# A hybrid retention, mLSTM and expert layer: rounded products first, a split activation, and earlier table loads

### Which function is being tuned?

```python
def hybrid_layer(x, ...):                                # x: 512 + 64 tokens of 1024
    proj = rmsnorm(x, norm1_g) @ w_in                    # q, k, v, gates of both branches
    y_r = head_norm(retention_chunked(rope(q_r), rope(k_r), v_r)) * silu(g_r)
    xc = silu(causal_conv(x_m, s_conv, conv_w, conv_b))
    q_m, k_m = xc @ w_mq * DH ** -0.5, xc @ w_mk         # by head
    h_m = head_norm(mlstm_chunked(q_m, k_m, v_m, i_pre, logf)) * sigmoid(o_m)
    merged = sigmoid(gate_r) * (y_r @ w_br) + sigmoid(gate_m) * (h_m @ w_bm)
    x = x + merged @ w_out
    return x + peer(rmsnorm(x, norm2_g), w_pq, sub_keys1, sub_keys2, expert_u, expert_v)

def peer(xn, ...):
    # 8 heads, top 16 of 128 x 128 product keys for every token and head
    return sum(g * gelu(expert_u[idx] . xn) * expert_v[idx])
y = rmsnorm(hybrid_layer(x), norm_f_g)
```

### What was edited?

It does four things. In every unit but a group's last, TensorE waits for hi alone, issues the hi*hi products of all tiles, then waits for lo and issues the other two; in a group's last unit nothing changes. In the first projection the hi of the first two weight units is written before the wait for the transposed input. The convolution's SiLU is cut in four parts of two channel blocks, put behind units of the value groups and the first output group. And one-element activations (one column in places) are put ahead of waits, with the function that comes next: Sqrt at the start, in the first merge's norm and before the last norm, Exp and Sqrt in the mLSTM block.

```diff
@@ SplitProducts.multiply (Merge.multiply alike)
+        for u in range(self.U - 1):
+            pe.wait_ge(self.hi, self.U * g + (u + 1))
+            for j in groups:
                 if u == 0:
                     free(j)
+                products(u, j, ((0, 0),))
+            pe.wait_ge(self.lo, self.U * g + (u + 1))
+            for j in groups:
+                ins = products(u, j, ((0, 1), (1, 0)))
+            ins.then_inc(self.steps, 1)
+        pe.wait_ge(self.lo, self.U * g + self.U)
+        for j in groups:
+            products(self.U - 1, j, ((0, 0), (0, 1), (1, 0))).then_inc(self.steps, 1)
@@ norm_and_retention_projection, scalar
+            act.wait_ge(warm_in, 1)
+            act.activation(warm, warm, ACT.Sqrt)
             for c in range(NT):
...
+            for u in range(2):
+                act.wait_ge(split.arrived[u], 16)
+                act.activation(split.ws[:, u, 0], split.unit(0, u), ACT.Copy)
             act.wait_ge(kept, 2 * NT)
-            for u in range(U):
+            for u in range(2):
+                k = slice(u * split.UK, (u + 1) * split.UK)
+                act.activation(split.xs[:, 0, k, :], xnT[:, k, :], ACT.Copy).then_inc(split.hi, 1)
+            for u in range(2, U):
                 split.split_hi(act, 0, u, True, xnT)
@@ mlstm_projection
+    silu_at = [(XG, U - 1), (XG + 1, 1), (XG + 1, U - 1), (XG + 2, 1)]
...
-                    if u == 0 and g == NG - 1:
-                        act.wait_ge(conv, 1)
-                        act.activation(xcT.rearrange("p k t -> p (k t)"), xcT.rearrange("p k t -> p (k t)"), ACT.Silu).then_inc(act_out, 1)
+                    if (g, u) in silu_at:
+                        some = xcT[:, EH * silu_at.index((g, u)):EH * (silu_at.index((g, u)) + 1), :].rearrange("p k t -> p (k t)")
+                        act.wait_ge(conv, EH * (silu_at.index((g, u)) + 1))
+                        act.activation(some, some, ACT.Silu).then_inc(act_out, 1)
@@ mlstm, scalar
+                act.activation(warm[0:1], T["ident"][0:1, 0:1], ACT.Exp)
                 act.wait_ge(S["expo"], FRONT.index(c) + 1)
...
+                act.activation(warm[0:1], T["ident"][0:1, 0:1], ACT.Sqrt)
                 act.wait_ge(S["var"], BACK.index(c) + 1)
@@ Merge.scalar, in the norm
+                    if s == 0 and not self.lead:
+                        act.activation(self.ms[:, NT - 1, :], self.ident[:, 0:1], ACT.Sqrt)
@@ experts, scalar
+            act.activation(warm, T["ident"][:, 0:1], ACT.Sqrt)
             norm_root(NT - 1)
```

More of the change, by code:

```diff
@@ L268, in multiply, with products @@
     def multiply(self, pe, g, bank, token_major, free, tiles=NT):
[L271 to L274, removed]
+        def products(u, j, passes):
+            for kk in range(self.UK):
+                k = u * self.UK + kk
+                for xp, wp in passes:
+                    flags = dict(start=k == 0 and xp + wp == 0, stop=k == KD - 1 and xp == 1)
+                    w = self.ws[:, u % 2, wp, kk]
+                    if token_major:
+                        ins = pe.matmul(bank[j][0:rows(j), :], self.xs[:, xp, k, j * P:j * P + rows(j)], w, **flags)
+                    else:
+                        for half in range(2):
+                            ins = pe.matmul(bank[2 * j + half][:, 0:HALF_TOK], w[:, j * P:(j + 1) * P],
+                                            self.xs[:, xp, k, half * HALF_TOK:(half + 1) * HALF_TOK], **flags)
+            return ins
@@ L275, in multiply @@
+        groups = range(tiles if token_major else GRP // P)
+        for u in range(self.U - 1):
+            pe.wait_ge(self.hi, self.U * g + (u + 1))
+            for j in groups:
                 if u == 0:
                     free(j)
[L277 to L291, removed]
+                products(u, j, ((0, 0),))
[6 more added lines that the diff above has]
+            products(self.U - 1, j, ((0, 0), (0, 1), (1, 0))).then_inc(self.steps, 1)
@@ L423, in norm_and_retention_projection @@
     ms = A.take(NT, 1)
+    warm = A.take(1)
     part = A.take(4, 2 * H, DK // 2)
@@ L433, in norm_and_retention_projection @@
     squares, roots, normed = sem("p1_squares"), sem("p1_roots"), sem("p1_normed")
-    turned, kept = sem("p1_turned"), sem("p1_kept")
+    turned, kept, warm_in = sem("p1_turned"), sem("p1_kept"), sem("p1_warm")
     copied, own, pool_own = sem("p1_copied"), sem("p1_own"), sem("p1_pool_own")
@@ L514, in scale @@
                 dve.tensor_scalar(x[0:n, c, :], x[0:n, c, :], ms[0:n, c, :], None, ALU.mult).then_inc(normed, 1)
+            dve.memset(warm, 1.0).then_inc(warm_in, 1)
             scale(0)
@@ L937, in mlstm_projection @@
     EH = DH // P
+    silu_at = [(XG, U - 1), (XG + 1, 1), (XG + 1, U - 1), (XG + 2, 1)]
+    assert KD == EH * len(silu_at) and XG == 2
     sums = bank[7][:, HALF_TOK:HALF_TOK + NT * H]
@@ L1050, in convolve @@
                             ins = dve.scalar_tensor_tensor(out=out, in0=src, scalar=w, in1=out, op0=ALU.mult, op1=ALU.add)
-                    if j == KD - 1 and i == CW - 1:
+                    if i == CW - 1 and src.shape != out_p.shape:
                         ins.then_inc(conv, 1)
@@ L1124, in _ @@
                 ins.then_inc(tail_turned, 1)
-            pe.wait_ge(act_out, 1)
             pe.wait_ge(wqk_in, 32)
             for h in range(H):
+                pe.wait_ge(act_out, h + 1)
                 for s, kept in ((0, q_kept), (1, k_kept)):
@@ L1159, in mlstm @@
     lf, a, b, m_prev, n_rows = env["prelude"]
-    m_last = A.take(2, H)
+    m_last, warm = A.take(2, H), A.take(1)
     top_, mb, u, w_prev, floor_ = A.take(H), A.take(2 * H), A.take(H), A.take(H), A.take(3, H)
@@ L2009, in turn, with products @@
             transpose_tile(pe, self.xn2[:, c, :], self.ident, self.turn_banks[i % 2], rows(c), self.turned, free_turned)
-        def multiply(g, u):
-            token_major = self.BRANCHES <= g < self.QUERIES
-            pe.wait_ge(self.lo, U * g + u + 1)
+        def products(g, u, j, passes):
+            for kk in range(self.UK):
+                k = u * self.UK + kk
+                for xp, wp in passes:
+                    flags = dict(start=k == 0 and xp + wp == 0, stop=k == KD - 1 and xp == 1)
+                    w = self.ws[:, u % 2, wp, kk]
+                    if self.BRANCHES <= g < self.QUERIES:
+                        n = rows(self.tiles[j])
+                        ins = pe.matmul(self.bank(g, j)[0:n, :], self.xs[:, xp, k, j * P:j * P + n], w, **flags)
+                    else:
+                        n = self.columns(g)
+                        ins = pe.matmul(self.bank(g, j)[:, 0:n], w[:, j * P:(j + 1) * P], self.xs[:, xp, k, 0:n], **flags)
+            return ins
+        def multiply(g, u):
+            if u == U - 1:
+                pe.wait_ge(self.lo, U * g + u + 1)
+                for j in range(self.products(g)):
+                    products(g, u, j, ((0, 0), (0, 1), (1, 0))).then_inc(self.steps, 1)
+                return
+            pe.wait_ge(self.hi, U * g + u + 1)
             for j in range(self.products(g)):
@@ L2016, in multiply @@
                     free(g, j)
[L2017 to L2031, removed]
+                products(g, u, j, ((0, 0),))
+            pe.wait_ge(self.lo, U * g + u + 1)
+            for j in range(self.products(g)):
+                ins = products(g, u, j, ((0, 1), (1, 0)))
+            ins.then_inc(self.steps, 1)
         for g in range(self.NG + 1):
@@ L2136, in experts @@
     onehot = A.take(2, TOPK, TOPK)
-    w, total = A.take(TOPK), A.take(1)
+    w, total, warm = A.take(TOPK), A.take(1), A.take(1)
     scores = A.take(NROUND, 2 * NKEY)
```

### What does the profiler show before the change?

The page is one execution under the profiler, slowest core; times in us unless marked ns, Lnnn a source line. Parts: engine busy times, 40 slices in busy tenths (PEclk is TensorE's granted clock), DMA queues, the critical chain, the costliest instruction groups (busy, mean ns, idle before and its releaser), DMA issues.

```text
span 2323.4 us, 29686 instructions
## 1 busy us (share of the span) xinstructions
PE 1804.4 (78%) x10221; PEld 986.7 (42%) x10221; DVE 1471.9 (63%) x3450; ACT 1056.6 (45%) x2706; POOL 681.1 (29%) x617
## 2 busy tenths in 40 slices
PE   7997998896985888888889777766666666666665
PEld 5775886566974555555554333331111111111110
DVE  3234362574555877766888766676666676666754
ACT  3242224454433555665545744454434344343443
POOL 0610000000001433433444334344434344343341
PEclk9998999998997999998999988897666666667666
DMA  4241421344735999999999999999999999999996
GB/s 162 77 141 54 147 73 57 114 146 146 247 118 213 414 416 414 415 415 415 403 415 415 400 418 418 418 416 415 422 421 420 417 406 421 421 418 417 412 420 272
DMA packets 168219, 741.52 MB, mean 319 GB/s; under 512 B 16017, under 2 KB 46805, under 8 KB 94216
## 3 DMA queue, kind: packets, MB, share of 16 engines
q0 software_dynamic: 82944, 604.02, 63.0%
q1 hardware_dynamic: 85128, 135.67, 17.3%
HBM read 719.55 MB, written 16.66 MB: 317 GB/s over the span
## 4 chain that ended last, share of the span: by engine, by line
DMA 40%; PE 15%; ACT 7%; DVE 6%; issue 2%; POOL 0%; ACTq 0%; POOLq 0%; DVEq 0%
DMA lower<-in_experts,upper 39%; PE bank L2499 8%; PE bank L2027 6%; DVE lower L2347 4%; ACT upper L2422 1%; ACT upper L2418 1%; ACT L2415 1%; PE bank L2024 1%; DMA upper<-in_experts,upper 1%; ACT upper L2415 1%; ACT L2401 1%; DVE upper_w_split L1906 0%; ACT upper_w_split L1821 0%; DVE lower L2362 0%; DVE upper L2347 0%
## 5 line engine op out<-in xcount | busy, mean ns | idle before, releaser
L2499 PE MATMUL bank<-lower,upper 64*64 64x512 f32 x4016 | 720.5, 804 | 338.1 <-ACT upper L2422 336.9
L2347 DVE SCALAR_TENSOR_TENSOR lower<-lower 128x1024 f32<-128x1024 f32 x502 | 614.3, 1224 | 336.4 <-DMA lower<-in_experts,upper 335.6
L2275 POOL DMA_INDIRECT lower<-in_experts,upper x502 | 549.4, 1094 | 793.1 <-PE bank L2499 763.2
L2027 PEld LDWEIGHTS bank<-upper_x_split,upper_w_split 128*128 128x128 f32 x2688 | 394.2, 202 | 188.6 <-issue 110.2
L2027 PE MATMUL bank<-upper_x_split,upper_w_split 128*128 128x320 f32 (+1 forms) x2688 | 437.1, 319 | 47.6 <-DVE upper_w_split L1906 35.5
L2499 PEld LDWEIGHTS bank<-lower,upper 64*64 64x64 f32 x4016 | 129.9, 160 | 808.7 <-ACT upper L2422 767.3
L2415 ACT ACTIVATE upper<-upper 128x1 f32<-128x1 f32 x576 | 115.6, 201 | 616.6 <-DVE lower L2347 522.4
L283 PE MATMUL bank<-upper_w_split,upper_x_split 128*128 128x512 f32 (+1 forms) x912 | 213.0, 395 | 11.2 <-DVE upper_w_split L265 11.2
L2275 POOL DMA_INDIRECT upper<-in_experts,upper x74 | 79.7, 1078 | 445.6 <-DVE upper L2329 300.1
L2422 ACT ACTIVATE upper<-lower,upper 128x64 f32<-128x64 f32 x576 | 200.4, 348 | 19.2
L2418 ACT ACTIVATE upper<-upper 128x1 f32<-128x1 f32 x576 | 169.7, 295 | 53.6 <-ACT upper L2415 0.4
(11 more groups left out here) (269 smaller groups left out, 1788.9 us busy)
## 6 DMA issues: line engine op xcount, KB each, us to landing
upper<-in_w_in SPq DMA_DIRECT2D x36, 512.0 KB, 3.6
lower<-in_w_pq SPq DMA_DIRECT2D x64, 256.0 KB, 7.6
lower<-in_w_in SPq DMA_DIRECT2D x64, 256.0 KB, 8.0
lower<-in_w_in SPq DMA_DIRECT2D x28, 512.0 KB, 3.7
upper<-in_state_C SPq DMA_DIRECT2D x8, 1024.0 KB, 8.4
out_C_s<-upper SPq DMA_DIRECT2D x16, 512.0 KB, 4.1
lower<-in_experts,upper POOLq DMA_INDIRECT x502, 16.2
lower<-in_x_prompt SPq DMA_DIRECT2D x8, 512.0 KB, 5.6
```

The lines of the kernel that those rows point to most:

```text
L2027: ins = pe.matmul(self.bank(g, j)[:, 0:n], w[:, j * P:(j + 1) * P], self.xs[:, xp, k, 0:n], **flags)
L2275: pool.indirect_dma_start(ring[place(n)], None, I["experts"], bass.IndirectOffsetOnAxis(numbers[:, g, k:k + 1], 0)).then_inc(arrived[place ...
L2347: dve.scalar_tensor_tensor(out=u, in0=u, scalar=1.0, in1=xn2[:, tile_of(g), :], op0=ALU.mult, op1=ALU.mult, accum_out=dots[:, g % 2, k:k + ...
L2499: ins = pe.matmul(sums_of(c)[i][j * QUAD:(j + 1) * QUAD, :], diag[half, n % NDIAG, :], ring[place(n)][half, D + j * GRP:D + (j + 1) * GRP] ...
```

### What were the times without the change?

| | us |
|---|---|
| median of 3 runs | 2329.05 (2328.15 to 2333.93) |
| profiled execution, its own time | 2325.39 |
| span of the profile | 2323.4 |
| TensorE matmuls busy | 1804.4 (78%) |
| VectorE busy | 1471.9 (63%) |
| ScalarE busy | 1056.6 (45%) |
| GpSimd busy | 681.1 (29%) |
| PEclk | mean granted clock 0.84 |

### What happened to the run time?

Faster: a run takes 0.94% less time than it did.

The changed kernel took 2310.72 us (median of 4 runs, 2306.5 to 2313.85), the one before 2331.49 us in the same comparison: a ratio of 0.9906, with a 95% interval from 0.9890 to 0.9922. It is about 1% faster. The forecast was 2309 us. (The 2329.05 us that the forecast set out from was the median of three of these four runs of the kernel before.)

What follows compares the result with a forecast made beforehand. Gathers fill the DMA engines from about 750 us; before that, block handovers and late operands idle a nearly full TensorE, and savings move the gathers forward whole. Terms sum to about 22 us, 20 kept: 2309 us, range 2301 to 2317 us.

Steps and rivals of the forecast that it cites:

- Nothing from the gathers: From about 750 us, expert-row gathers fill the DMA engines at 415 GB/s, so reordered products win nothing there.
- The feared disturbance of the stream: Shifted earlier work slows the long gathers: 1% over 1,570 us costs 16 us, kernel 2335 us; chance of slower 0.03.
- The first merge: First merge, 10.76 us idle at its start, mostly weights arriving: hi first, smaller waits and Sqrt table give 6 us.
- the same again at its output product: First merge's output product: issuing hi first gives another 1.9 us, as at the merge's start.
- The SiLU of the convolution: A 4.05 us SiLU leaves TensorE idle 5.24 us; in four parts it hides in ScalarE's slack: 6 us, clock kept.
- The kernel's start: First split product, 5.25 us idle before 23.05 us: earlier start, shorter Sqrt table and kept clock give 6 us together.
- TensorE starts some 3.6 us sooner: Kernel's start: with weights rounded early and only hi awaited, TensorE's first product comes some 3.6 us earlier.
- the first Sqrt table takes about 1 us less: Kernel's start: the first Sqrt table was to cost about 1 us less, part of 6 us there.
- with a shorter gap the clock should not drop: Kernel's start: TensorE's shorter idle time should leave its clock up, part of 6 us there.
- The units before the first gather: Eight short units relay ScalarE, VectorE and TensorE strictly; hiding a third of the products behind VectorE gives about 3 us.
- The mLSTM block: Its table loads already run while their operations wait, so the extra activations cost 0.5 to 1 us.
- The last table load: At the kernel's end, a 1.28 us table load on the closing chain goes away.

### Why was the prediction right?

The time is inside the range, 1.7 us from the forecast, and the mechanism is the one forecast. That the number came out so close is in part luck: the forecast kept 20 us of a sum of 22 us, and by the traces two terms of 6 us brought 3.4 and 3.8 us and one of 3 us brought 0.9 us, while a third of 6 us brought 9.1 us and the stretch of the gathers another 1.4 us.

**The main cause.** The kernel is 20.8 us faster (2331.49 to 2310.72 us) because TensorE idles less, and keeps its clock, at a few places in the 700 us before the expert gathers, so that the gathers start 16.0 us sooner, at 711.31 us instead of 727.35 us. The largest part is TensorE's order, hi*hi before the remainders are there: alone it made the kernel 9.6 us faster (2328.71 to 2319.13 us), and with it undone the changed kernel took 2318.24 us, 7.5 us more. The convolution's SiLU in four parts alone gave 7.0 us, the early table loads alone 4.7 us, and the early rounding of the first weights 1.0 to 1.2 us by the traces. As ratios, the first three are 0.0041, 0.0037 and 0.0025 and come to 0.0103, and the whole change has 0.0094: the parts add up within their intervals.

**Nothing from the gathers: right.** The forecast was that reordered products win nothing where the gathers fill the DMA engines. The stretch from the first gather to the last group of products took 1584.4 us before and 1583.0 us after. The feared disturbance of the stream did not come; all eight kernels lie between 1583.0 and 1584.7 us.

**The first merge, 6 us forecast, 9.1 us measured (141.1 to 132.0 us).** The forecast was 1.9 us at the block's first product, "the same again at its output product", 1 us in smaller waits and 1.3 us for the table. The step that was too small is the second. TensorE's order alone brought the block to 133.6 us. TensorE's idle time ahead of the output product was 3.59 us before, and its clock stood at half speed for the next 5 us; with four products put ahead of it the idle time was 2.7 us and the clock stayed full. The shorter idle time is 0.9 us; the clock is about 3 us, by TensorE's busy time in the block, 124.9 us before and 121.9 us with the order alone. The row of the idle time was read, the price of the clock behind it was not. The smaller waits gave about 2 us and the first product 1.8 us.

**The SiLU of the convolution, 6 us forecast, right, but not all of it arrived.** With its four parts alone the mLSTM projection took 137.5 us in place of 143.6 us. With the whole change it took 139.8 us, since the new order cost 2 us in the same block, which the forecast lacked altogether: TensorE came to the fourth tile of the first group before VectorE had released its bank, and waited 1.9 us. With the whole change but the old order in that one group the block took 137.75 us and the wait was gone.

**The kernel's start, 6 us forecast, 3.4 us measured** (3.1 us to the first product, 0.3 us in the block behind it). "TensorE starts some 3.6 us sooner" was right by itself: from ScalarE's first rounding of the input to the first product it was 4.76 us before and 1.21 us after, 2.6 us by the order and 1.0 us by the early rounding. Two steps failed. One is "the first Sqrt table takes about 1 us less". With the early loads alone the first product came at 23.25 us, against 23.05 us before: the input's fourth tile arrived between 9.9 and 12.3 us from one execution to the next and came behind the table in any case. The other is "with a shorter gap the clock should not drop". The idle time shrank from 5.25 to 1.71 us, and the clock was at its lower level behind it all the same: 0.72 of full speed in the first 6 us of products, against 0.64 before. In the changed kernel with TensorE's old order it had idled 4.31 us there, and its clock was full. The first 6 us of products, of the changed kernel and then of that one (window, length, busy us of TensorE, its weight loads, VectorE, ScalarE and GpSimd, then the clock, the DMA engines' share and GB/s):

```profile
19.97:25.97 6.00, 6.00 (x19) 4.66 (x20) 4.90 (x4) 1.00 (x1) 0.00 (x0) 0.72 0.52 182
```

```profile
23.36:29.36 6.00, 6.00 (x20) 4.81 (x20) 2.35 (x2) 0.00 (x0) 0.00 (x0) 1.00 0.61 175
```

So the length of the gap did not decide here whether the clock dropped.

**The units before the first gather, 3 us forecast, 0.9 us measured.** The step that was too large is that a third of the products hides behind VectorE. With TensorE's order alone it was 1.5 us. Each pair of the eight units takes 3.4 us in place of 3.85 us once they run, but with the whole change the first products ran at half clock for 5 us, where the first 5 us had 0.69 of full speed before; at nearly the same clock as before (0.68), with the order alone, the 1.5 us show.

**The mLSTM block, 0.5 to 1 us lost forecast, 1.3 us measured, for another reason.** The extra one-element activations cost nothing that can be seen: with them and the old order the block took 136.8 us, as against 137.0 us before, and without them but with the new order 138.8 us. Nor is it the new order, which doesn't touch this block's own code: two kernels that have it with the extra activations, the changed one with the old order in one group of the projection and the changed one without the early rounding, took 136.9 and 137.1 us here. What differs is at which moment of the block's first microseconds the clock falls.

**The last table load, 1.28 us: right**, 8.28 to 7.00 us from the last products to the last store.

### What carries over to other kernels?

When an operand comes in two halves from two engines in a row, issue what needs only the first half first, and look at the places where a stage begins: the order is worth up to the second half's making time there (2.6 us at this kernel's start) and next to nothing where both halves are ready ahead (137.5 and 137.8 us for the mLSTM projection with the old order and with the new one in all groups but the first). Price an idle time of TensorE with a range for the clock behind it, and with what the reordered engine will now reach too early. And look whether a wait sits on data or on a transfer before taking a table load out of its way.

### What did the runs show of the hardware?

The granted clock makes blocks of unchanged code differ by more than many changes do. The mLSTM block took 136.8 to 137.1 us in five kernels and 138.3 to 138.8 us in three, by whether the clock fell to 1.2 GHz in its first 2 us or later. The length of the idle time ahead did not tell: at the kernel's start 4.31 us of it left the clock full in one kernel, and 1.71 us was followed by the lower level in another. Retention took 84.77 us in one execution and 81.3 us in the kernel before, with the same waits of TensorE for VectorE (13.7, 4.9 and 2.9 us in both). Two stretches of it, of the kernel before with only the early table loads and then of the kernel before (the clock is the third number from the end of a row):

```profile
190.00:195.00 5.00, 2.43 (x10) 1.94 (x9) 3.43 (x9) 2.29 (x6) 0.00 (x0) 0.70 0.00 0
195.00:200.00 5.00, 5.00 (x16) 4.06 (x15) 0.00 (x0) 0.09 (x1) 0.00 (x0) 0.62 0.00 0
```

```profile
190.00:195.00 5.00, 2.62 (x14) 2.40 (x15) 2.98 (x7) 2.08 (x4) 0.00 (x0) 1.00 0.00 0
195.00:200.00 5.00, 4.41 (x27) 3.44 (x26) 2.32 (x10) 1.09 (x2) 0.00 (x0) 1.00 0.00 0
```

The clock dropped in one and not in the other, after nearly the same activity (TensorE was busy 25.6 and 25.9 of the 32 us before), and 26 matmuls were done in place of 41. Over the whole block the clock was 0.84 and 0.87, and TensorE was busy for 62.2 and 58.7 us. The scatter of one kernel's times, 2326 to 2334 us before, is of that size; that it is the clock everywhere was not shown. The Trainium skill, page "TensorE: Matmul & The Clock Gate", section "What's actually happening", says that the window by which the clock is decided runs freely and doesn't start with the kernel. The runs agree in so far as the same code fell to the lower level at different moments.
